# Another order of the mixer and top-k steps; four places for staged gates, sent by SP; one one-hot row in four made by ACT

## The diff under test

The list of steps has another order (an excerpt below: the start, and where the top-k begins). In the gate stage ACT makes `hot_j` of the first token of every batch of four, as relu(1 - (iota - key)^2), in two instructions with a wait between them; DVE makes the other three, and all four `hot_i`. The staged gates have four places instead of two, two of them in `acc[:, 0]`, and SP sends them, after the loads of the first four expert tiles. DVE waits for the sends ahead of its first write to `acc[:, 0]`.

```diff
@@ steps()
-        ("N", 0), ("NM", 0), ("ADA_COL", SH1), ("NX", 0), ("N", 1), ("ADA_COL", SC1), ("NM", 1), ("T", 0), ("NX",
-        1), ("P", 0), ("PU", 0), ("PR", 0), ("PK", 0), ("S1", 0), ("N", 2), ("T", 1), ...
+        ("N", 0), ("ADA_COL", SH1), ("NM", 0), ("ADA_COL", SC1), ("NX", 0), ("N", 1), ("T", 0), ("P", 0), ("NM",
+        1), ("NX", 1), ("PU", 0), ("PR", 0), ("PK", 0), ("S1", 0), ("N", 2), ("T", 1), ...
...
-        ("W", 2), ("F2", 1), ("WM", 2), ("W2", 2), ("WT", 3), ("F1", 2), ("Q", 0), ("FM", 2), ("TA", 0), ("TB",
-        0), ("W", 3), ("TA", 1), ("WM", 3), ("W2", 3), ("FX", 2), ("F2", 2), ("F1", 3), ("FM", 3), ("TB", 1), ...
+        ("W", 2), ("F2", 1), ("WM", 2), ("W2", 2), ("WT", 3), ("F1", 2), ("Q", 0), ("TA", 0), ("TB", 0),
+        ("FM", 2), ("FX", 2), ("W", 3), ("TA", 1), ("WM", 3), ("W2", 3), ("F1", 3), ("F2", 2), ("Q", 1), ...
@@ SP
+            for n in range(TRING):
+                tile_loads(n, n)
+            with sp.Fori(0, BATCHES // 8, 1) as i:
+                for slot in range(4):
+                    sp.wait_ge(gate_stored, i * 8 + (2 * slot + 4))
+                    sp.dma_start(gates_dram[...], gate_stage[slot]...).then_inc(gate_spooled[slot], 16)
@@ ACT
-            def spool(m, side):
-                act.wait_ge(gate_stored, 2 + 2 * (m + 1))
-                act.dma_start(gates_dram[...], gate_stage[:, side]...).then_inc(gate_spooled[side], 16)
-            def spool_gates(m, side):
-                for j in range(2):
-                    rows_ = store_gates(m * 2 + j, j, m * SPOOL_T + j * BATCH)
-                    nc.scalar.activation(gate_stage[...], rows_, ACT.Copy).then_inc(gate_stored, 1)
+            def second_key_row(n, m):
+                act.wait_ge(gate_full, n + 1)
+                act.wait_ge(hot_j_ready, n + 1)
+                nc.scalar.activation(far, iota[:], ACT.Square,
+                                     bias=key_now[:, m // 4, 1, m % 4 * BATCH:m % 4 * BATCH + 1],
+                                     scale=-1.0).then_inc(far_ready, 1)
+                act.wait_ge(far_ready, n + 1)
+                nc.scalar.activation(hot_j[:, m % 2, 0], far, ACT.Relu, bias=one, scale=-1.0).then_inc(hot_j_ready, 1)
+            def stage_gates(i, m):
+                if m % 2 == 0:
+                    act.wait_ge(gate_spooled[m // 2], i * 16 + 16)
+                rows_ = store_gates(i * 8 + m, m % 2, i * (8 * BATCH) + m * BATCH)
+                nc.scalar.activation(gate_stage[m // 2][...], rows_, ACT.Copy).then_inc(gate_stored, 1)
+            def gate_step(i, m):
+                if m % 4 == 0:
+                    act.wait_ge(key_now_ready, i * 2 + (m // 4 + 1))
+                second_key_row(i * 8 + m, m)
+                if m:
+                    stage_gates(i, m - 1)
...
+            with act.Fori(0, BATCHES // 8, 1) as i:
+                for m in range(8):
+                    gate_step(i, m)
+                stage_gates(i, 7)
@@ DVE, ada_col and hot_rows
+                if not ada_chunks[0]:
+                    dve.wait_ge(c_ready, 1)
...
-                        V.tensor_scalar(hot_j[:, side, t], iota[:], key_now[:, r, 1, at_:at_ + 1], None, ALU.is_equal)
+                        if t:
+                            V.tensor_scalar(hot_j[:, side, t], iota[:], key_now[:, r, 1, at_:at_ + 1], None,
+                                            ALU.is_equal)
@@ DVE, ahead of the experts
+            dve.wait_ge(gate_stored, 2 + BATCHES)
+            for slot in range(4):
+                dve.wait_ge(gate_spooled[slot], 16 * (SPOOLS // 4 + 1))
             for b in range(GATHER_B):
                 V.memset(acc_odd, 0.0)
                 link(V.memset(acc[:, 0], 0.0))
@@ PE, gate_products
                 pe.wait_ge(hot_ready, n + 1)
+                pe.wait_ge(hot_j_ready, n + 2)
                 pe.wait_ge(gate_stored, n + 1)
```

More of the change, by code:

```diff
@@ new lines, in steps @@
+        1), ("NX", 1), ("PU", 0), ("PR", 0), ("PK", 0), ("S1", 0), ("N", 2), ("T", 1), ("S2", 0), ("P", 1),
+        ("NM", 2), ("ADA_COL", (GT1, 0, 1)), ("LN", 0), ("PR", 1), ("ADA_COL", (GT1, 1, 2)), ("PK", 1),
+        ("ADA_COL", (GT1, 2, 3)), ("NX", 2), ("LX", 0), ("ADA_COL", (GT1, 3, 8)), ("ADA_COL", (SH2, 0, 1)),
+        ("PU", 1), ("ADA_COL", (SH2, 1, 2)), ("O", 0), ("G", 0), ("S1", 1), ("ADA_ROW", GT1), ("N", 3), ("OS",
+        0), ("T", 2), ("S2", 1), ("NM", 3), ("OM", 0), ("LN", 1), ("ADA_COL", (SH2, 2, 3)), ("OX", 0),
@@ new lines, in steps @@
+        ("ADA_COL", (SH2, 3, 4)), ("LX", 1), ("NX", 3), ("P", 2), ("ADA_COL", (SH2, 4, 5)), ("PR", 2),
+        ("ADA_COL", (SH2, 5, 6)), ("PU", 2), ("ADA_COL", (SH2, 6, 8)), ("ADA_COL", (SC2, 0, 1)), ("PK", 2), ("O",
+        1), ("S1", 2), ("ADA_COL", (SC2, 1, 2)), ("T", 3), ("G", 1), ("OS", 1), ("ADA_COL", (SC2, 2, 3)), ("S2",
+        2), ("ADA_COL", (SC2, 3, 4)), ("OM", 1), ("ADA_COL", (SC2, 4, 5)), ("LN", 2), ("ADA_COL", (SC2, 5, 6)),
+        ("OX", 1), ("P", 3), ("ADA_COL", (SC2, 6, 7)), ("PU", 3), ("PR", 3), ("LX", 2), ("ADA_COL", (SC2, 7, 8)),
@@ L96, in steps @@
+        ("PK", 3), ("ADA_COL", (GT2, 0, 2)), ("WT", 0), ("O", 2), ("ADA_COL", (GT2, 2, 4)), ("G", 2), ("S1", 3),
+        ("ADA_COL", (GT2, 4, 5)), ("OS", 2), ("LN", 3), ("LX", 3), ("OM", 2), ("W", 0), ("ADA_COL", (GT2, 5, 6)),
+        ("WT", 1), ("WM", 0), ("S2", 3), ("W2", 0), ("OX", 2), ("G", 3), ("F1", 0), ("W", 1), ("ADA_COL", (GT2,
[8 rows of a table added]
     ]
@@ L228, in hybrid_block @@
         key_now = at_keys(2 * 3 * 4 * BATCH).rearrange("p (r a t) -> p r a t", r=2, a=3)
+        far = at_keys(P)
+        one = at_keys(1)
         x1_dense = W[:, 2816:2816 + DENSE_B * D].rearrange("p (b n) -> p b n", b=DENSE_B)
@@ L291, in hybrid_block @@
         zeros = weights[:, TRING - 1, 0:P]
-        gate_stage = dot_junk.rearrange("p r n -> p (r n)").bitcast(F32).rearrange(
-            "p (r q t i) -> p r q t i", r=2, q=2, i=QT)
+        gate_stage = [rows_.rearrange("p (r q t i) -> p r q t i", r=2, q=2, i=QT)[:, r]
+                      for rows_ in (dot_junk.rearrange("p r n -> p (r n)").bitcast(F32), acc[:, 0]) for r in range(2)]
         diag2 = weights.rearrange("p r t -> p (r t)")[:, 0:4 * P]
@@ L399, in hybrid_block @@
         zeros_ready = sem("zeros_ready")
+        key_now_ready = sem("key_now_ready")
+        far_ready = sem("far_ready")
+        hot_j_ready = sem("hot_j_ready")
         hot_ready = sem("hot_ready")
@@ L402, in hybrid_block @@
         gate_stored = sem("gate_stored")
-        gate_spooled = [sem(f"gate_spooled{r}") for r in range(2)]
+        gate_spooled = [sem(f"gate_spooled{r}") for r in range(4)]
         gate_back = [sem(f"gate_back{r}") for r in range(2)]
@@ L523, in tile_loads @@
                 sp.dma_start(tile_up[r], up[bass.ds(n * P, P), :]).then_inc(tile_up_in[r], 16)
+            for n in range(TRING):
[3 more added lines that the diff above has]
+                    sp.wait_ge(gate_stored, i * 8 + (2 * slot + 4))
+                    sp.dma_start(gates_dram[:, :, bass.ds(i * (4 * SPOOL_T) + slot * SPOOL_T, SPOOL_T), :]
+                                 .rearrange("q p t i -> p q (t i)"),
+                                 gate_stage[slot].rearrange("p q t i -> p q (t i)")).then_inc(gate_spooled[slot], 16)
             for q in range(QUARTERS):
-                with sp.Fori(q * QT // TRING, (q + 1) * QT // TRING, 1) as i:
+                with sp.Fori(max(q * QT // TRING, 1), (q + 1) * QT // TRING, 1) as i:
                     for r in range(TRING):
@@ L530, in _ @@
                     if q == 0:
-                        for side in range(2):
-                            sp.wait_ge(gate_spooled[side], 16 * (SPOOLS // 2))
+                        for slot in range(4):
+                            sp.wait_ge(gate_spooled[slot], 16 * (SPOOLS // 4 + 1))
                     sp.wait_ge(weights_ready, (q + 1) * QT)
@@ L776, in store_gates @@
                 return rows_[:, 2:4]
-            def spool(m, side):
-                act.wait_ge(gate_stored, 2 + 2 * (m + 1))
-                act.dma_start(gates_dram[:, :, bass.ds(m * SPOOL_T, SPOOL_T), :].rearrange("q p t i -> p q (t i)"),
-                              gate_stage[:, side].rearrange("p q t i -> p q (t i)")
-                              ).then_inc(gate_spooled[side], 16)
-            def spool_gates(m, side):
-                for j in range(2):
-                    rows_ = store_gates(m * 2 + j, j, m * SPOOL_T + j * BATCH)
-                    nc.scalar.activation(gate_stage[:, side, :, j * BATCH:(j + 1) * BATCH, :], rows_,
-                                         ACT.Copy).then_inc(gate_stored, 1)
+            def second_key_row(n, m):
[10 more added lines that the diff above has]
+                rows_ = store_gates(i * 8 + m, m % 2, i * (8 * BATCH) + m * BATCH)
+                nc.scalar.activation(gate_stage[m // 2][:, :, m % 2 * BATCH:(m % 2 + 1) * BATCH, :], rows_,
+                                     ACT.Copy).then_inc(gate_stored, 1)
+            def gate_step(i, m):
```

(12 more changed lines are left out.)

## What the kernel has to compute

```python
SEQ, D_MODEL = 512, 1024; PEER_HEADS, PEER_TOPK, PEER_N_KEYS = 8, 16, 128    # 16,384 experts

def peer_ffn(h, w_query, sub_keys, expert_down, expert_up):
    q = (ht @ w_query).reshape(T, PEER_HEADS, 2, PEER_QDIM // 2)
    sc = jnp.einsum('thpd,hpnd->thpn', q, sub_keys)
    sub_s, sub_i = lax.top_k(sc, PEER_TOPK)
    cand_s = sub_s[:, :, 0, :, None] + sub_s[:, :, 1, None, :]
    cand_i = sub_i[:, :, 0, :, None] * PEER_N_KEYS + sub_i[:, :, 1, None, :]
    top_s, top_j = lax.top_k(cand_s.reshape(...), PEER_TOPK)
    experts = jnp.take_along_axis(cand_i.reshape(...), top_j, axis=-1)
    gates = jax.nn.softmax(top_s, axis=-1)
    ...   # per token: u = expert_down[experts]; w = expert_up[experts]
    a = gelu(einsum('tkd,td->tk', u, x));  y = einsum('tk,tkd->td', gates * a, w)

def reference(...):
    c_act = jax.nn.silu(c)
    mod = c_act @ w_ada + b_ada                       # six vectors: shifts, scales, gates
    h = rms_norm(x, g_pre_mix) * (1.0 + sc1) + sh1
    y = hybrid_mixer(h, ...)   # w_in, windowed attention beside spatial gating, norms, w_out
    x = x + gt1 * rms_norm(y, g_post_mix)
    h = rms_norm(x, g_pre_ffn) * (1.0 + sc2) + sh2
    return x + gt2 * rms_norm(peer_ffn(h, ...), g_post_ffn)
```

## The kernel as it stood

| what | before |
|---|---|
| median of three runs (lowest to highest) | 1683.56 us (1681.48 to 1687.9) |
| profiled execution: own time / span | 1685.71 us / 1683.8 us |
| busy over the span: PE, DVE, ACT, POOL | 1376.9, 1241.3, 267.9, 643.1 us |
| 0 to 330 us: PE, DVE, ACT busy | 248.7, 173.3, 91.9 us |
| 330 to 456.5 us: PE, DVE, ACT busy | 111.3, 107.7, 24.2 us |
| 456.5 to 583 us: PE, DVE, ACT busy; granted clock | 83.3, 119.8, 40.4 us; 0.89 |
| 610 to 1683.8 us: PE, DVE busy; DMA share | 909.7, 824.1 us; 0.96 |

### Its profile

The page is one execution under the profiler, slowest core; times in us unless marked ns, Lnnn a source line. Parts: engine busy times, 40 slices in busy tenths (PEclk is TensorE's granted clock), DMA queues, the critical chain, the costliest instruction groups (busy, mean ns, idle before and its releaser), DMA issues.

```text
span 1683.8 us, 19634 instructions
## 1 busy us (share of the span) xinstructions
PE 1376.9 (82%) x5086; PEld 915.0 (54%) x5086; DVE 1241.3 (74%) x3029; ACT 267.9 (16%) x667; POOL 643.1 (38%) x553
## 2 busy tenths in 40 slices
PE   0978888999666698979849998849988988989894
PEld 0445445688555565646536565526655655555552
DVE  5465753488799876878858778786787887877866
ACT  1322233221233311011001010110101101101101
POOL 0000010000100055555745556554565566565462
PEclk9989989999889999999979999979999999999987
DMA  9532520233332279989999999999999999999995
GB/s 368 208 112 80 215 92 39 89 137 138 148 124 70 71 267 350 410 351 372 399 363 409 379 373 411 375 355 408 373 409 378 377 410 389 378 393 369 390 364 210
DMA packets 140818, 486.25 MB, mean 289 GB/s; under 512 B 15072, under 2 KB 25056, under 8 KB 140384
## 3 DMA queue, kind: packets, MB, share of 16 engines
q0 software_dynamic: 73728, 268.47, 40.6%
q1 hardware_dynamic: 57328, 205.13, 31.8%
q10 hardware_dynamic: 9712, 12.06, 2.0%
HBM read 473.02 MB, written 12.58 MB: 288 GB/s over the span
## 4 chain that ended last, share of the span: by engine, by line
DMA 27%; PE 22%; DVE 21%; issue 18%; POOL 7%; DVEq 2%; ACT 2%; SPq 0%; POOLq 0%; ACTq 0%
DMA work<-in_down,staged 17%; PE mm L1372 7%; DMA work<-in_up,staged 6%; POOL work L576 6%; DVE work L1235 4%; PE mm L1420 4%; PE mm L1468 4%; DVE W L1226 3%; DVE W L1225 2%; PE mm L1515 2%; DMA wring<-in_down_tiles 2%; DVE W L1249 1%; PE tr L1507 1%; DVE x_sb L1249 1%; PE mm L1378 1%
## 5 line engine op out<-in xcount | busy, mean ns | idle before, releaser
L1515 PE MATMUL mm<-h2T,wring 128*128 128x256 f32 x2048 | 468.3, 383 | 47.2 <-DMA wring<-in_down_tiles 47.2
L1515 PEld LDWEIGHTS mm<-h2T,wring 128*128 128x128 f32 x2048 | 393.4, 192 | 155.8 <-issue 83.7
L1235 DVE CUSTOM_DVE_ANT_0 work<-work,x_sb 128x1024 bf16<-128x1024 f32 x256 | 307.7, 1223 | 126.6 <-DMA work<-in_down,staged 125.0
L576 POOL DMA_INDIRECT work<-in_down,staged x256 | 286.9, 1121 | 268.4 <-DVE work L1235 188.1
L576 POOL DMA_INDIRECT work<-in_up,staged x256 | 317.4, 1240 | 165.5 <-DVE x_sb L1249 83.6
L1526 PE MATMUL sc<-h2T,work 128*128 128x512 f32 x256 | 140.5, 677 | 65.4 <-DVE work L1255 65.4
L1249 DVE SCALAR_TENSOR_TENSOR x_sb<-work,x_sb 128x1024 f32<-128x1024 f32 x128 | 164.1, 1282 | 21.4 <-DMA work<-in_up,staged 13.3
L1249 DVE SCALAR_TENSOR_TENSOR W<-work,W 128x1024 f32<-128x1024 f32 x128 | 164.1, 1282 | 18.8 <-DMA work<-in_up,staged 18.8
L1526 PE MATMUL sc<-wring,work 128*128 128x512 f32 x256 | 126.6, 618 | 31.3 <-DVE work L1255 31.2
L1507 PE MATMUL tr<-W 128*128 128x128 f32 x512 | 84.5, 318 | 52.5 <-DVE W L1226 48.7
L805 ACT ACTIVATE work<-work 128x4 f32<-128x4 f32 x64 | 13.1, 205 | 705.0 <-DVE work L1235 705.0
(11 more groups left out here) (233 smaller groups left out, 1486.6 us busy)
## 6 DMA issues: line engine op xcount, KB each, us to landing
wring<-in_down_tiles SPq DMA_DIRECT2D x128, 512.0 KB, 8.8
wring<-in_up SPq DMA_DIRECT2D x64, 512.0 KB, 6.9
h2T<-in_up SPq DMA_DIRECT2D x64, 512.0 KB, 6.7
wring<-in_w_ada SPq DMA_DIRECT2D x48, 512.0 KB, 5.5
wring<-in_w_query SPq DMA_DIRECT2D x32, 512.0 KB, 3.2
gates_kept<-work ACTq DMA_DIRECT2D x32, 256.0 KB, 2.2
W<-gates_kept SPq DMA_DIRECT2D x2, 4096.0 KB, 12.8
W<-in_w_in SPq DMA_DIRECT2D x3, 2048.0 KB, 17.3
```

What stands on the lines that cost most here:

```text
L576: nc.gpsimd.indirect_dma_start(ring[:, r % RING], None, table, bass.IndirectOffsetOnAxis(ap=staged[:, side, r:r + 1], axis=0),).then_inc(a ...
L1235: V.tensor_tensor_reduce(out=dot_junk[:, r % 2], in0=down_ring[:, r], in1=h2[:, b], scale=1.0, scalar=0.0, op0=ALU.mult, op1=ALU.add, accu ...
L1515: last = T.matmul(mm[:, bank, 0:DT], tile_down[slot][:, k], h2T[:, 0, k], start=(k == 0), stop=(k == KD - 1))
```

## Expected

The prediction took DVE to bound the gate stage and DMA (0.96) to fill the expert stage. It summed 1683.6 - 12 (gate stage) - 2 - 1.5 - 1 (order of steps) = 1667 us, 8 times in 10 between 1656 and 1678.

## Timing with the edit

Run time went down by 0.63%.

| | before | after |
|---|---|---|
| median (lowest to highest), 20 runs each | 1684.18 us (1675.07 to 1694.52) | 1677.05 us (1658.54 to 1694.46) |
| ratio after / before (95% interval) | | 0.9937 (0.9915 to 0.9959) |
| profiled execution, own time / span | 1685.71 / 1683.8 us | 1675.99 / 1674.2 us |
| busy DVE, ACT | 1241.3, 268.0 us | 1228.7, 313.2 us |
| last score of the queries ends | 442.67 us | 447.22 us |

The ratio leaves out runs more than 1.5% above the fastest of the same kernel (four of the changed kernel, none of the other), the medians do not; by the ratio the change is worth 10.6 us (0.0063 x 1684), by the medians 7.1 us. The gate stage became 10.05 us shorter; the steps ahead of it took 4.6 us longer in these two executions. The rest is code that the change leaves alone.

A forecast was written before the change was run, and what follows sets the result against it.

The forecast's parts named there:

- 12 from the gate stage: Gate stage: 13 us for rows taken off DVE, partly given back where PE's clock is low; counted as 12 us.
- 4.5 from the new order of steps: Steps ahead of the gate stage: 2 us at the start, 1.5 for block 2's normalisation, 1 for the remaining list.
- DVE bounds the gate stage: Gate stage: DVE's two overlapping groups are busy 158.9 us in 126.5, with idle time of 6.9 us in all.
- ACT has room for the row: Gate stage: ACT's two instructions and copies take 1.5 us in a batch that should take about 1.75; fits narrowly.
- the 1 taken off for it: Gate stage: low PE clock, 0.89 on the mean, gives back part of about 13 us, leaving 12.
- the term of 13 us: Gate stage: DVE loses 64 of 256 second-key rows at 0.20 us each, about 13 us, up to 16.
- The waits of ACT for its own stores cost nothing: Gate stage: ACT idles 91.2 us ahead of line 775, so its store waits cost nothing; moving them mainly makes room.
- Its first part: Start of the kernel: DVE takes its first modulation chunk without waiting for ACT's first square; mixer loads gain some 2 us.
- Its second part: Mixer: block 2's normalisation (line 749, 1.04 us) moves ahead of W 3 on ACT, sparing PE's wait; 1 to 2 us.
- the rest, put at 1 us: Remaining changes in the list of steps, which could not be summed: minus 1 us, within 6 either way.
- The expert stage should only start earlier: Expert stage, at 0.96 of DMA: claimed only to start earlier, with no term of its own in the sum.
- The forecast slower end: Gate stage: ACT's work, copies and products in series, 2.25 us a batch, 1697 us; slower by over 0.5% given 0.05.

## Afterwards

### Why the prediction was right on the direction and too large in size

1667 us was forecast, 16.6 us less: 12 from the gate stage and 4.5 from the new order of steps. The kernel became faster by 10.6 us by the ratio (0.9937, 0.9915 to 0.9959), 7.1 us by the medians; its median, 1677.05 us, lies just inside the slow end of the range of 1656 to 1678. **The main cause is the gate stage: from its first to its last product it fell from 125.7 to 115.6 us.** With the new gate stage alone and the old order of steps the ratio was 0.9932, as good as the whole change; with the new order alone it was 1.0015. TensorE's clock, granted at 0.89 in the stage before and 0.94 after, does not make the gain: where it was full in both, four batches took 7.6 us before and 6.86 or 7.46 after.

**DVE bounds the gate stage, and one row in eight off DVE is worth 0.20 us a batch, 13 us in all: borne out at the steady pace.** Four batches take 6.86 us where nothing else intervenes, and took 7.64 us with the places and sends of the change but all rows on DVE. That is 0.195 us a batch, 12.5 us over 64. The pitch between starts was the right price, not the 0.28 us that one such instruction lasts.

**ACT has room for the row, if narrowly: true on the mean, not at the edge of a round.** ACT's loop makes row m ahead of staging batch m - 1, but behind batch 7 of a round stands its staging, and the next round's first row comes after it. There PE starts about 1 us late, and four batches take 7.46 us: 0.60 us at each of seven edges between rounds is 4.2 us. Another 1.3 us, near the 1 taken off for it, went in two stretches where PE's clock was granted at 0.79. With that one row moved ahead of the staging nearly all stretches of four batches took 6.86 us and the stage 109.9 us. So the term of 13 us, less 1 for the clock, came to 7.7 (123.3 us with all rows on DVE to 115.6); with the row moved it came to 13.3. The pair of instructions, put at 0.8 us at most, took 0.84: square and relu of 128 columns lasted 402 ns each, longer than the 0.384 us of a plain copy of 256 columns. The Trainium skill, in "ScalarE: Activation LUTs", "What ACT_TABLE_LOAD costs", gives 280 ns and 0.833 ns a column for an activation with a bias by pointer. By these figures an estimate for 128 columns is 387 ns, and the trace agrees within 4%. The Trainium skill, in "ScalarE: Activation LUTs", "Table sets: the hidden batching unit", says that cheap functions such as relu and copy stand in every table set; the trace agrees, with no table load between 240 and 591 us.

**The waits of ACT for its own stores cost nothing: wrong by 2.4 us.** Most of their time is harmless, as forecast. One of them is not: at 466 us, while the first expert tiles load, a send held its place so long that ACT stood for 5.94 us, PE for 3.54 and DVE for 3.1. With four places and SP's sends, and every row left on DVE, the stage took 123.3 instead of 125.7 us. A sum of idle time hides such a wait; the chain of waits showed it, as one piece of 6.36 us on that send. So it is luck in part that the stage gave 10 us, near the 12 forecast: the row gave less than its term, and a term put at nothing gave 2.4.

**The new order of steps gives 4.5 us: this is the step that failed.** With the new order alone the ratio was 1.0015 (0.9984 to 1.0045), where 4.5 us less would be 0.9973. Its first part, 2 us at the start, came to nothing. DVE's first chunk began 0.9 us earlier, but the loads ran at a DMA share of 0.98 to 45 us in the kernel before and 0.99 in the changed one, and the first projection started at 40.8 to 42.3 us with the new order and at 40.6 to 42.2 with the old one. Its second part, 1.5 us for the normalisation that PE waited for behind the output product of block 3, came to 0.1: the normalisation left the chain, and that product's own squares, rsqrt and scaling took its place. PE stood for 1.75 us behind it instead of 1.81, and the next query started 16.60 us after the product's start instead of 16.71, within 0.01 us in every trace of either order. Of the rest, put at 1 us, something is there: from the first projection to the last score PE was idle for 43.0 to 45.3 us with the new order and 46.1 to 46.7 with the old, some 2 us less in all. But it drowns in TensorE's clock. The new order, up to the last score the same code in four profiled executions, needed from 397.5 us (41.0 us of it at half clock) to 406.4 us (58.1); the old order 398.0 (37.5) to 402.7 (44.4). At equal time at half clock the new order was 3 us shorter. Yet it gained nothing in whole runs: beside the kernel before, the ratios are 0.9918 with the new and 0.9897 with the old order, both with the early row; 0.9937 and 0.9932 without it; 1.0015 and 1 with the old gate stage. Each of the three differences lies within its intervals. Whether the new order itself lets the clock fall more often stays open.

**The expert stage should only start earlier: nothing contradicts it, and its own scatter is large.** From the last product of the gate stage to the end it took 1094.5 to 1111.8 us in eight executions of unchanged code; the 4.4 us between the two first traces are within that.

The forecast slower end, row, copies and products in series at 2.25 us a batch, did not come: a batch took 1.72 us at the steady pace.

### What to carry to other kernels

Price work taken off a pipelined engine by the distance between starts, and then look for the place where the engine that takes it over has it in another order: a loop that is software-pipelined inside but drains at the end of each round pays there. Look for the longest single wait of a resource, not for the sum, before calling its waits free. And where the same code differs by 9 us between executions by its time at half clock, a reordering worth 5 us can't be read from one trace of each: compare at equal time at half clock, by the busiest engine's idle time, or by medians of many runs.

### What the runs showed of the hardware

The clock fell to half (1.2 GHz) again and again in the mixer, where PE alternates between long products and short bursts with waits: from the first projection to the last score the granted clock was 0.93 to 0.95 on the mean. Behind the projection of block 3 it fell between 208 and 209 us in the kernel before, between 206 and 207 us in the change, where the short products of line 1513 then took 3.60 us instead of 1.97, and not until 215 us with all rows on DVE, with the same code as the change up to there. An us more at half clock cost 0.5 us of the way from the first projection to the last score (406.4 - 397.5 over 58.1 - 41.0, two executions of the same code).
